# Nine of ten weight units of a sparse-attention input projection as seven half-size products, with page and bias loads put behind it

**Profile.** How to read it: one execution, slowest core, us unless ns; L and a number is a source line. 1 busy time by engine, 2 the same in 40 slices (tenths; PEclk the granted TensorE clock), 3 DMA queues, 4 the chain that set the end, 5 groups by cost and what they waited for, 6 DMA issues and landing times. The chain is left out here.

```text
span 2383.4 us, 37660 instructions
## 1 busy us (share of the span) xinstructions
PE 2283.0 (96%) x14910; PEld 1705.0 (72%) x14910; DVE 1062.1 (45%) x1959; ACT 565.0 (24%) x1303; POOL 1114.8 (47%) x1004
## 2 busy tenths in 40 slices
PE   9999999889999999999999999999999999999997
PEld 7775444466777777767777778687776767777776
DVE  2112786445430242267986646463543153302422
ACT  1002666311000000136554323232420010000011
POOL 3331554255663465375665242342425466634653
PEclk9999999999999999999999999999999999999999
DMA  9723000742211222212222020110203112112211
GB/s 341 238 79 131 1 1 1 238 157 71 71 71 71 88 79 81 107 67 73 61 69 72 6 107 2 57 57 23 90 6 145 72 71 71 71 71 89 89 71 40
DMA packets 53144, 197.14 MB, mean 83 GB/s; under 512 B 15410, under 2 KB 26418, under 8 KB 36978
## 3 DMA queue, kind: packets, MB, share of 16 engines
q1 hardware_dynamic: 45778, 173.59, 20.3%
q0 software_dynamic: 3856, 15.61, 1.9%
q10 hardware_dynamic: 3344, 5.61, 1.1%
HBM read 170.86 MB, written 32.17 MB: 85 GB/s over the span
## 5 line engine op out<-in xcount | busy, mean ns | idle before, releaser
L1803 PE MATMUL ps<-xn,ring 128*128 128x288 f32 x768 | 198.9, 408 | 5.4 <-DVE xn L1906 3.2
L1803 PE MATMUL ps<-hid,ring 128*128 128x288 f32 x768 | 192.8, 406 | 0.0
L1803 PEld LDWEIGHTS ps<-xn,ring 128*128 128x128 f32 x768 | 145.6, 190 | 48.0 <-DVE xn L1906 5.9
L1803 PEld LDWEIGHTS ps<-hid,ring 128*128 128x128 f32 x768 | 145.9, 190 | 40.4 <-ACT p L1840 0.7
L1886 POOL TENSOR_TENSOR prod<-prod,rstd 128x1152 f32<-128x1152 f32 x32 | 83.8, 2620 | 179.7 <-DVE prod L1970 163.4
L1840 ACT ACTIVATE p<-ps 128x288 f32<-128x288 f32 x48 | 19.7, 410 | 597.4 <-PE ps L1803 597.4
L245 PE MATMUL ps<-xn,ring 128*128 128x288 f32 x576 | 140.1, 407 | 1.8 <-DMA ring<-in_w_nsa_in 1.8
L3215 PE MATMUL ps<-xn,ring 128*128 128x288 f32 x512 | 137.1, 415 | 3.6 <-PE ps L3284 3.6
L862 POOL TENSOR_SCALAR ring<-ring,fac 128x128 f32<-128x128 f32 (+2 forms) x96 | 92.6, 981 | 96.1 <-DVE fac L1098 96.1
L1803 PE MATMUL ps<-x_sum,wsum 128*128 128x288 f32 x512 | 130.6, 407 | 3.4 <-DVE x_sum L1910 1.9
L245 PEld LDWEIGHTS ps<-xn,ring 128*128 128x128 f32 x576 | 109.6, 190 | 32.2 <-DMA ring<-in_w_nsa_in 2.3
(11 more groups left out here) (503 smaller groups left out, 4800.8 us busy)
## 6 DMA issues: line engine op xcount, KB each, us to landing
ring<-in_w_mlp SPq DMA_DIRECT2D x64, 1024.0 KB, 4.8
ring<-in_w_gdn_in SPq DMA_DIRECT2D x16, 1024.0 KB, 4.8
ring<-in_w_nsa_in SPq DMA_DIRECT2D x9, 1024.0 KB, 15.8
ring<-in_w_gdn_z SPq DMA_DIRECT2D x8, 1024.0 KB, 4.9
x<-in_seq_state SPq DMA_DIRECT2D x4, 2048.0 KB, 8.4
out_seq_state<-x SPq DMA_DIRECT2D x4, 2048.0 KB, 10.9
ring<-in_w_gdn_out SPq DMA_DIRECT2D x8, 1024.0 KB, 5.7
out_win_old<-in_win_rows POOLq DMA_DIRECT2D x1, 8064.0 KB, 47.7
```

The costliest lines, as they stand in the source:

```text
L1803: mm = nc.tensor.matmul(S.ps[:, base + BANK[p], 0:HT], stationary(p, blk.units[pair // 4], pair % 4), moving(blk.kind, p, pair), start=pai ...
```

**Timings so far.**

- time before, median of 3: 2382.31 us (2381.31 to 2386.65)
- profiled execution: 2385.12 us, span 2383.4 us
- TensorE matmul busy: 2283.0 us (96%)
- VectorE, ScalarE, GpSimd busy: 1062.1, 565.0, 1114.8 us
- TensorE's matmuls of projection units 1 to 9 (line 245): 140.1 us, 576 records
- TensorE's matmuls of unit 0 (line 218): 15.7 us, 64 records

**Computes.**

```python
def rmsnorm(x, w):
    xf = x.astype(jnp.float32)
    y = xf * lax.rsqrt(jnp.mean(xf * xf, axis=-1, keepdims=True) + RMS_EPS)
    return (y * w.astype(jnp.float32)).astype(x.dtype)

def nsa_project(xn, w_in):
    n, t, _ = xn.shape
    p = xn @ w_in
    q = p[..., :NSA_Q_WIDTH].reshape(n, t, NSA_HEADS, NSA_HEAD_DIM)
    kv_end = NSA_Q_WIDTH + NSA_N_KV * NSA_KV_WIDTH
    kv = p[..., NSA_Q_WIDTH:kv_end].reshape(n, t, NSA_N_KV, NSA_KV_GROUPS, NSA_HEAD_DIM)
    gates = jax.nn.sigmoid(p[..., kv_end:].astype(jnp.float32)).reshape(n, t, NSA_HEADS, 3)
    return q, kv, gates
...
    past = cache_kv_l[page_table]
    past_len = past.shape[1] * past.shape[2]
    past = past.reshape(n, past_len, NSA_CACHED, NSA_KV_GROUPS, NSA_HEAD_DIM)
    full = jnp.concatenate([past, kv[:, :, :NSA_CACHED].astype(past.dtype)], axis=1)
    kc = compress(full[:, :, 0], cw1[0], cw2[0], cpe[0])
    vc = compress(full[:, :, 1], cw1[1], cw2[1], cpe[1])
```

**Patch.** Units 1 to 9 of the projection are laid out by quadrants (two halves of the input features by two halves of the output features) and computed with seven products of 4 matmuls each in place of eight. VectorE makes four sums of weight quadrants for each unit and four sums of the input's quadrants once; ScalarE copies three of the products out of PSUM and a fourth into the result; VectorE adds the rest together and scales. The order of the seven products and their PSUM banks is the one that the MLP stage uses: `PRODUCTS = (1, 5, 6, 2, 7, 4, 3)`, `BANK = {1: 0, 2: 0, 6: 1, 7: 1, 5: 2, 3: 2, 4: 3}`, `OPENS = (1, 5, 6, 4)`.

The input's sums lie in raw tile 2, the weights' sums and the copied products in `toep` and `rowb`. So the pages of tile 2 are issued after the projection, on three queues, and `toep` and `rowb` are read after it too. The writes of the spread bias move from ScalarE's queue to the sync queue, among the weight loads. TensorE's order behind the projection becomes tile 0, tile 1, gates, tile 2, tile 3.

```diff
 def setup_vector(...):
...
+    sums(0)
     dve.wait_ge(u.line_mm, 1)
...
+    sums(1)
     dve.wait_ge(u.root, 1)
...
 @block.sync
-            dense_loads(sp, S, d)
+            sp.dma_start(w2[:], S.dram["cmp_w2"]).then_inc(w2_in, 16)
+            for unit in range(SLOTS, NB):
+                if unit == SLOTS:
+                    sp.wait_ge(first_mm, 2)
+                else:
+                    sp.wait_ge(d.product, 7 * (unit - SLOTS))
+                sp.dma_start(S.ring[:, unit % SLOTS], d.weights[unit]).then_inc(d.loaded[unit % SLOTS], 16)
+                if unit == SLOTS:
+                    setup_near_out(sp, S, setup)
+                if unit < 2 * SLOTS:
+                    setup_rows_out(sp, S, setup, 4 * (unit - SLOTS), 4)
+            for kind in range(2):
+                sp.wait_ge(d.product, 7 * (6 + kind))
+                sp.dma_start(S.ring[:, 2 + kind], S.dram["cmp_w1"][:, kind]).then_inc(w1_in, 16)
+            sp.wait_ge(d.product, 7 * (NB - 1))
+            sp.wait_ge(S.pages_in, 16)
+            late_pages(sp, 2, (0,), early_rows[0])
+            sp.wait_ge(c12, NB - 1)
             setup_bias_back(sp, S, setup)
...
             sp.wait_ge(product, 2)
-            late_pages(sp, 0)
+            late_pages(sp, 3, (0, 2), late[0])
...
 @block.gpsimd
-            for u in (0, 2, 1):
+            for u in range(2):
...
+            pool.wait_ge(d.product, 7 * (NB - 1))
+            late_pages(pool, 2, (1,), early_rows[1])
             pool.wait_ge(product, 2)
-            late_pages(pool, 1)
+            late_pages(pool, 3, (1, 3), late[1])
...
 @block.tensor
+            for n in range(1, NB):
+                base = 4 * (n % 2)
+                pe.wait_ge(d.loaded[n % SLOTS], 16 * (n // SLOTS + 1))
+                for p in PRODUCTS:
...
+                    for pair in range(4):
+                        mm = nc.tensor.matmul(S.ps[:, base + BANK[p], 0:HT], stationary(p, n, pair), moving7(p, pair),
+                                              start=pair == 0 and p in OPENS, stop=pair == 3, skip_group_check=True)
+                    mm.then_inc(d.product, 1)
...
             first(0)
+            pe.wait_ge(early[1], 16 * NSEQ * NPG)
+            pe.wait_ge(prompt_in, 8)
+            first(1)
             gates()
             second(0)
...
-            first(1)
+            first(2)
             turn_gates()
-            pe.wait_ge(early[2], 16 * NSEQ * NPG)
-            first(2)
             second(1)
...
 @block.scalar
-            setup_bias_out(act, S, setup)
+            for n in range(1, NB):
...
+                a_.activation(p1, S.ps[:, base, 0:HT], ACT.Copy).then_inc(p1_read, 1)
...
+            act.wait_ge(S.pages_in, 16)
+            act.wait_ge(d.product, 7 * (NB - 1))
+            late_pages(act, 2, (2, 3), early_rows[2])
...
 @block.vector
+            def sum_weights(n):
+                slot, s2 = n % SLOTS, n % 2
+                dve.wait_ge(d.loaded[slot], 16 * (n // SLOTS + 1))
+                if n > 2:
+                    dve.wait_ge(d.product, 7 * (n - 2))
+                v.tensor_tensor(wsum[:, s2, 0], quad[:, slot, 2], quad[:, slot, 3], ALU.add).then_inc(w_summed, 1)
+                v.tensor_tensor(quad[:, slot, 2], quad[:, slot, 0], quad[:, slot, 2], ALU.subtract).then_inc(w_summed, 1)
...
+            for n in range(1, NB):
+                if n + 1 < NB:
+                    sum_weights(n + 1)
+                combine(n)
```

More of the change, by code:

```diff
@@ L195, in dense_loads, with dense_products @@
             refill(v, v % SLOTS, chunks_done(v - SLOTS))
-def dense_products(pe, S, d, moving, scaled=None, between=None, first_in=None):
+def dense_products(pe, S, d, moving, between=None):
     gb = d.body_groups()
@@ L204, in dense_products @@
     iters = d.units // body
[L206 to L221, removed]
     def group(it, g):
-        if first_in is not None and it == 0 and g == 0:
-            return first_group()
         for ks in range(d.kslots):
@@ L262, in dense_products, with first_unit @@
         group(iters, g)
+def first_unit(pe, S, moving, scaled, first_in, first_mm):
+    nc = S.nc
+    for k in range(KD):
+        pe.wait_ge(*first_in[k // 2])
+        pe.wait_ge(scaled[k % 2], k // 2 + 1)
+        for m in range(2):
+            w = S.ring[:, 0, k * 256 + m * 128:k * 256 + m * 128 + 128]
+            x = moving(k)
+            for half in range(2):
+                mm = nc.tensor.matmul(S.pairs[:, m, half, :], w, x[:, half * HT:half * HT + HT], start=k == 0, stop=k == KD - 1)
+            if k == KD - 1:
+                mm.then_inc(first_mm, 1)
 def dense_chunks(eng, S, d, emit, after=None, ready=None):
@@ L374, in setup_loads @@
         sp.dma_start(S.ring[:, slot], d.weights[slot]).then_inc(d.loaded[slot], 16)
-    d.prefetched = True
     sp.dma_start(S.pages[:], S.dram["pages"]).then_inc(S.pages_in, 16)
@@ L378, in setup_loads, with setup_near_out, setup_rows_out @@
     sp.dma_start(S.gatew[:], S.dram["gate_w"]).then_inc(u.const_in, 16)
[L381 to L385, removed]
+def setup_near_out(sp, S, u):
+    near = S.near_dram[0:1, :]
+    sp.wait_ge(u.line_sb, 2)
+    sp.dma_start(bass.AP(near.tensor, 0, [[128 * NEAR, H], [NEAR, 128], [1, NEAR]]),
                  u.line[:, DMAX - 255:DMAX - 255 + NEAR].unsqueeze(1).broadcast_to([H, 128, NEAR])).then_inc(u.line_out, 16)
-    act.dma_start(bass.AP(rows.tensor, 0, [[TD * ROW, H], [ROW + 1, TD], [1, PAST + 2 * TD - 1]]),
-                 u.line[:, 0:PAST + 2 * TD - 1].unsqueeze(1).broadcast_to([H, TD, PAST + 2 * TD - 1])).then_inc(u.line_out, 16)
+def setup_rows_out(sp, S, u, first, count):
+    rows = S.rows_dram[0:1, :]
+    sp.dma_start(bass.AP(rows.tensor, first * TD * ROW, [[TD * ROW, count], [ROW + 1, TD], [1, PAST + 2 * TD - 1]]),
+                 u.line[first:first + count, 0:PAST + 2 * TD - 1].unsqueeze(1).broadcast_to([count, TD, PAST + 2 * TD - 1])
+                 ).then_inc(u.line_out, 16)
 def setup_bias_back(sp, S, u):
-    sp.wait_ge(u.line_out, 32)
+    sp.wait_ge(u.line_out, 80)
     near, rows = S.near_dram[0:1, :], S.rows_dram[0:1, :]
@@ L448, in setup_tensor, with setup_vector @@
     mm.then_inc(u.summed, 1)
-def setup_vector(dve, S, u, sq, bank_free):
+def setup_vector(dve, S, u, sq, sums):
     v = S.nc.vector
     dve.wait_ge(u.norm_in, 16)
-    dve.sem_inc(bank_free, 2)
     high = KD // 2
@@ L471, in setup_vector @@
     v.tensor_copy(u.line[:, 512:LREV], S.ps[0:16, 5, 0:LREV - 512]).then_inc(u.line_sb, 1)
-    dve.wait_ge(u.line_sb, 2)
-    dve.sem_inc(bank_free, 1)
     dve.wait_ge(u.summed, 1)
@@ L476, in setup_vector @@
                     ).then_inc(u.mean, 1)
-    dve.wait_ge(u.mean, 1)
-    dve.sem_inc(bank_free, 1)
+    sums(1)
     dve.wait_ge(u.root, 1)
@@ L517, in nsa_in_stage, with stationary, moving7 @@
         setup = Setup(S, sb)
+        first_mm, made = sem("nsa_in_first_mm"), sem("nsa_in_made")
+        sum_set, w_summed = sem("nsa_in_x_sums"), sem("nsa_in_w_summed")
+        p1_read, p5_read, p6_read = sem("nsa_in_p1_read"), sem("nsa_in_p5_read"), sem("nsa_in_p6_read")
+        u2_set, u3_set, c11, c22, c21, c12 = (sem(f"nsa_in_{k}") for k in ("u2_set", "u3_set", "c11", "c22", "c21", "c12"))
+        early_rows = [sem(f"cmp_pages2_{q}") for q in ("sp", "pool", "act")]
+        x_sum = raw_b[:, 0:16 * HT].rearrange("p (s a t) -> p s a t", s=4, a=4)
+        toep = S.toep[:].rearrange("p h t -> p (h t)")
+        wsum = toep[:, 0:3072].rearrange("p (b s c) -> p b s c", b=2, s=3)
+        p1, p5, p6 = (toep[:, 3072 + HT * k:3072 + HT * k + HT] for k in range(3))
+        u2 = S.rowb[:, 0:HT]
+        u3 = S.kc[:].rearrange("p n u c -> p (n u c)")[:, 0:HT]
+        xq = S.xn[:].rearrange("p (a m) (h t) -> p a (m h) t", m=2, h=2)
+        quad = S.ring[:].rearrange("p s (q c) -> p s q c", q=4)
+        prod = lambda n: S.qkv[:, 2 * n:2 * n + 2]
+        NB = 10
+        def stationary(p, unit, k):
+            slot, s2 = unit % SLOTS, unit % 2
+            where = {1: quad[:, slot, 0], 2: quad[:, slot, 1], 7: quad[:, slot, 2], 4: quad[:, slot, 3],
+                     5: wsum[:, s2, 0], 6: wsum[:, s2, 1], 3: wsum[:, s2, 2]}[p]
+            return where[:, 128 * k:128 * k + 128]
+        def moving7(p, pair):
+            return {1: xq[:, pair, 0], 2: xq[:, pair, 2], 3: xq[:, pair, 3], 5: x_sum[:, 0, pair],
+                    6: x_sum[:, 1, pair], 7: x_sum[:, 2, pair], 4: x_sum[:, 3, pair]}[p]
+        SUMMED = {5: 1, 7: 2, 6: 3, 3: 4}
+        X_SUMMED = {5: 1, 6: 2, 7: 3, 4: 4}
         w1 = S.ring[:, 2:4].rearrange("p s (o i c) -> p s o i c", o=2, i=HALF)
         raw = [raw_a[:], S.x[:].rearrange("p k t -> p (k t)"), raw_b[:], raw_a[:]]
-        sq = raw_b[:, 0:KD * T].rearrange("p (k t) -> p k t", k=KD)
+        sq = S.qkv[:, 20 - KD:20]
         pages = lambda u: raw[u].rearrange("p (n a) -> p n a", a=PAGE)
@@ L526, in moving, with late_pages @@
             return tile[:, g, i]
-        def late_pages(eng, queue):
+        def late_pages(eng, u, columns_of, signal):
```

(174 more changed lines are left out.)

**After the run.** New time over old: 1.0084, so slower.

The changed kernel took 2405.42 us (median; 2404.2 to 2408.91) against 2384.07 us of the kernel before beside it: a ratio of 1.0084, 95% interval 1.0071 to 1.0097, so about 20 us slower. The profiled execution's span went from 2383.4 to 2402.6 us.

What follows compares the result with a forecast made beforehand. The prediction took TensorE to set the pace in the input projection. Its terms, 14 + 1.8 - 0.5 - 4 - 3, gave about 8 us saved: 2374 us, range 2364 to 2383 us.

Steps and rivals of the forecast that it cites:

- I expect it about 4 us after TensorE wants it: Input projection: the load of unit 5, now behind the 3 MB bias spread, comes about 4 us late for TensorE.
- The slow case of the prediction: Bias read holds the sync queue 11.7 us, spread holds unit 5 12 us, 11.6 us saved: near 2390 us; slower: chance 0.08.
- the bias read: Behind the projection, the sync queue issues the 2 MB read of the bias between cache pages, 11.7 us to landing.
- Unit 4 [...] should come some 6 us earlier without that rival: Input projection: unit 4, which came at 75.35 us, lands some 6 us earlier once the spread is issued after it; 1.8 us gained.
- The products: Input projection, nine units: 504 matmul records in place of 576 take 11.6 to 17.5 us off the path, taken as 14.
- The 0.5 us for VectorE's first sums: Ahead of the first unit with seven products: VectorE's new sums cost at most 0.5 us.
- The lower end: Input projection: 504 records at the MLP's 0.255 us each take 128.5 us, so 11.6 us saved.
- The wait behind the projection: Compression's last product waits some 3 us longer, its pages issued on the sync queue behind other pages and the bias read.
- the forecast of 8.3 us saved: Whole kernel: the sum 14 + 1.8 - 0.5 - 4 - 3, given as about 8 us saved; faster: chance 0.74.

**Why the prediction was wrong.**

**The main cause, outright.** The kernel became slower because the 3 MB write that spreads the biases was put on the queue that loads the weights. It held that queue's issue for 57.73 us, the load of the sixth weight unit (unit 5, as they count from 0) was issued at 84.00 us in place of some 40 us, and TensorE stood still 19.35 us for it. Moving that write back to ScalarE's queue, all else as changed, took the kernel from 2405.4 to 2384.9 us; making the move alone in the kernel before took that from about 2385 to 2405.8 us.

**The step that failed: "I expect it about 4 us after TensorE wants it".** That was the price of the moved write for unit 5; it measured 19.35 us. The prediction had seen that the issue behind the same write was held for 55.7 us on ScalarE's queue, and still reckoned the load of unit 5 as if only its 3 MB stood ahead of it. Here a held issue is not a slow transfer that shares bandwidth: the load isn't sent until 84.00 us. With the write issued at about 26 us, a hold of 55.7 us would end near 82 us. TensorE then started on the unit 25.5 us after the issue (84.00 to 109.49 us); the small row writes were issued around it, and why it took longer than the 15.8 us that the loads of these weights took by median in the kernel before wasn't tested. The slow case of the prediction, unit 5 held for 12 us and the bias read for 11.7 us with 11.6 us saved, was put near 2390 us; its own terms add up to about 2393 us, and the wait that came was longer still.

**"Unit 4 [...] should come some 6 us earlier without that rival": wrong.** TensorE started on this unit, the last one loaded ahead of the moved write, at 74.82 us, about as before (75.35 us), and since the seven products want it sooner, its wait rose from 1.8 to 7.4 us. The rival was not the spread of the biases: with that write sent after all weights, unit 4 still came at 75.04 us. With the 8 MB copy of the window rows sent later instead, it was not waited for at all. The prediction priced only the load rivals that the change moved, and not the one that stayed.

**The products: the mechanism right, the size a little low.** Seven products in place of eight were to save 14 us, from a range of 11.6 to 17.5. A unit takes 13.58 us against 15.55 us before ((168.57 - 26.79 - 1.83) / 9 for units 1 to 9), 17.7 us for nine. The 0.5 us for VectorE's first sums didn't show: the first new product began at 26.49 us, before at 26.79 us. The lower end came from dividing the busy time of the MLP's group by its records. Busy time divided by the count gives the interval only for a long unbroken group. In the sevens each product's records overlap those of the next, which belong to another group, and the overlap is counted in both: a group of eight is busy for 2.10 us, but the next one starts 1.94 us after it. Starts of successive groups in the timeline give the cost without that.

**The clock was left out.** Behind the two waits TensorE's records ran at about half speed for some us (granted clock 0.57 from 75.0 to 78.3 us and 0.50 from 109.0 to 113.4 us). 153.89 us from the first new product to the compression, less 26.77 us of waits, less nine units of 13.58 us, leaves 4.9 us for it. So 24.9 us of added waits and 4.9 us of clock stand against 17.7 us saved, and the compression starts about 12 us late.

**The wait behind the projection: size right by luck, cause wrong.** The compression's last product was to wait some 3 us longer, for its pages, which the sync queue would issue behind other pages and the 2 MB read of the bias. It began 40.7 us behind the projection's end in place of 37.7 us. But the bias read was no part of it: the issue behind it took 2.25 us, and the last product started without waiting for its pages. What took the time was the third tile, whose pages are now sent after the projection. ScalarE issued 16 of them before it could go on with the first tile:

```profile
181.74 19.86 ACTq L558 DMA_DIRECT2D cmp_raw_b<-in_cache_cmp  x16
```

Its result for the first tile ended at 204.84 us; TensorE, which had waited 0.72 us, used it from 204.89 us and then waited another 1.18 us. The third tile's product ran for 9.9 us in place of 8.2, at a granted clock of 0.83.

**What no step had: 6 us in code that wasn't touched.** The change shortened TensorE's program by 110 instructions, and a stretch of the gated delta net some 1,000 us later grew from 587.7 to 593.4 us. Adding 110 idle instructions to a version of the changed kernel brought it to 588.1 us; adding 146 to the kernel before, which shifts it by 256 against the changed ones, took it to 595.0 us. Padding a program lengthens or shortens the stretch, then, though nothing in it changes. The Trainium skill, page "Runtime: NRT & Kernel Launch", section "Instruction fetch mechanics", says that an engine's instructions are refilled in blocks of 16 KiB, 256 instructions, at a cost mostly hidden. The traces agree on the block (in the changed kernel 119 packets of the instruction queue moved 1.95 MB, 16.4 KB each) and fit a period of 256 instructions, of which one shift was tried; hidden it was not: the kernel without the padding showed a stop of 1.54 us that the padded one lacks. The packets of that queue moved with the program: one of them starts 227.4 to 227.8 us into the stretch in the three kernels where it takes about 588 us, and 218.3 to 221.1 us into it in the five others. The stop of 1.54 us began 0.8 us after such a packet started. That the stops are waits for a refill is inferred from this and the shifts, and that the refill met other traffic there is only argued: a load of 2 MB of state was under way shortly before that stop.

Against the forecast of 8.3 us saved, the span of the traced execution became 19.2 us longer. Of that difference 15.4 us are unit 5's wait beyond the 4 us, 7.4 us unit 4's wait, 4.9 us the clock and 4.5 us code that wasn't touched; the products gave back 3.7 us beyond the 14, and terms of about 1 us in all are left.

So with the bias write out of the way the change ends even with the kernel before (2385.14 us against 2385.09). In the trace with that write sent after all weights, of the 17.7 us that the products save 9.8 us were left at the start of the compression (unit 4's wait of 7.19 us and the lower clock behind it took most of the rest), 7.1 us at the barrier (215.18 us against 222.27 us), and 6.3 us of those went in the stretch of the gated delta net (594.0 us against 587.7 us). The span was 2382.5 us against 2383.4 us.

**What to carry to other kernels.**

Before moving a transfer to another queue, look in the timeline at how long the issue behind it was held where it is now: that hold can go along (here 55.7 us on the one queue and 57.73 us on the other), and then stops whatever is next on the new queue. A stage made shorter wants its loads sooner, so a load that came just in time becomes the limit. Moving the transfer beside it takes that wait away, but what it meets in its new place counts too: with the window copy sent later the compression started 19.5 us sooner, and the barrier was reached no sooner than in the kernel before. And when code that wasn't touched changes its time by a few us, compare its length over several versions, and shift the program by a known number of instructions before looking for another reason.

**What the runs showed of the hardware.**

The hold at the queue's issue hangs on what runs beside the transfer: the same 3 MB write held the issue behind it for 57.73 us with the window copy alongside and for 13.47 us without. It stops only what stands behind it on its own queue: written from ScalarE's queue with no issue behind it, the same write ended its issue at 28.25 us, and ScalarE began its first copy of a product at 28.70 us. The Trainium skill, page "DMA: Bandwidth & Descriptors", section "Issuing engines are not separate DMA queues", says that starting DMAs on several engines only saves the time in which the issuing engine starts them, which is usually small relative to the DMA itself. Here the queue was held for 57.73 us, for a transfer that took 60.3 us to land from ScalarE's queue, and the choice of queue alone was worth 20 us; the measurement decides.
